# Rotary position: swapping the halves of a head by DMA or by a TensorE product

**Profiler page.** The page is one execution under the profiler, slowest core; times in us unless marked ns, Lnnn a source line. Parts: engine busy times, 40 slices in busy tenths (PEclk is TensorE's granted clock), DMA queues, the critical chain, the costliest instruction groups (busy, mean ns, idle before and its releaser), DMA issues.

```text
span 1934.2 us, 23827 instructions
## 1 busy us (share of the span) xinstructions
PE 1799.9 (93%) x8318; PEld 1420.8 (73%) x8318; DVE 1072.3 (55%) x1819; ACT 914.9 (47%) x1558; POOL 792.4 (41%) x413
## 2 busy tenths in 40 slices
PE   5999995899998399989999999999999999999995
PEld 4777765777777367667788888887776788888884
DVE  4455445999999358874555555223335555555121
ACT  5555543878777234434444444332446444444221
POOL 3222133666676132233344444443442344444441
PEclk9999997999999699999999999999999999999998
DMA  5332324899996222222222222333431223323331
GB/s 187 129 119 77 131 76 148 317 370 363 360 361 246 100 76 68 64 57 64 69 96 98 98 97 90 98 100 94 133 99 45 74 90 98 98 98 95 94 96 54
DMA packets 67130, 252.73 MB, mean 131 GB/s; under 512 B 12813, under 2 KB 16014, under 8 KB 54619
## 3 DMA queue, kind: packets, MB, share of 16 engines
q1 hardware_dynamic: 61962, 243.37, 37.4%
q0 software_dynamic: 5072, 8.11, 1.2%
HBM read 248.05 MB, written 15.29 MB: 136 GB/s over the span
## 4 chain that ended last, share of the span: by engine, by line
PE 53%; ACT 2%; DVE 1%; issue 0%; POOL 0%; DVEq 0%; ACTq 0%
PE ps L202 16%; PE ps L204 16%; PE ps L203 16%; PE ps L509 1%; PE ps L522 1%; PE ps L532 1%; ACT prob L642 1%; PE ps L560 1%; ACT probT L649 0%; PE ps L540 0%; DVE selb L1148 0%; DVE m L1147 0%; POOL ring_wl L269 0%; PE ps L555 0%; DVE fo L2544 0%
## 5 line engine op out<-in xcount | busy, mean ns | idle before, releaser
L269 POOL TENSOR_TENSOR ring_wl<-ring_w,ring_wh 128x1024 fp32r<-128x1024 f32 (+1 forms) x229 | 542.8, 2372 | 944.7 <-ACT ring_wh L261 944.7
L202 PE MATMUL ps<-two_x_high,ring_wh 128*128 128x512 f32 x1064 | 422.2, 397 | 0.0
L203 PE MATMUL ps<-two_x_low,ring_wh 128*128 128x512 f32 x1064 | 414.7, 390 | 0.0
L204 PE MATMUL ps<-two_x_high,ring_wl 128*128 128x512 f32 x1064 | 414.6, 390 | 0.0
L261 ACT CAST ring_wh<-ring_w 128x1024 fp32r<-128x1024 f32 (+1 forms) x229 | 235.1, 1029 | 205.4 <-PE ps L204 204.5
L202 PEld LDWEIGHTS ps<-two_x_high,ring_wh 128*128 128x128 f32 x1064 | 199.9, 188 | 50.1 <-issue 8.3
L203 PEld LDWEIGHTS ps<-two_x_low,ring_wh 128*128 128x128 f32 x1064 | 200.1, 188 | 42.9 <-issue 2.4
L204 PEld LDWEIGHTS ps<-two_x_high,ring_wl 128*128 128x128 f32 x1064 | 200.0, 188 | 42.0
L913 ACT ACTIVATE acc<-ps,param 128x512 f32<-128x512 f32 x88 | 68.6, 780 | 171.9 <-DVE ps L933 171.9
L202 PE MATMUL ps<-hid_high,ring_wh 128*128 128x512 f32 x352 | 136.9, 389 | 0.0
L203 PE MATMUL ps<-hid_low,ring_wh 128*128 128x512 f32 x352 | 136.9, 389 | 0.0
(11 more groups left out here) (311 smaller groups left out, 3323.3 us busy)
## 6 DMA issues: line engine op xcount, KB each, us to landing
ring_w<-in_w_ff_up SPq DMA_DIRECT2D x88, 512.0 KB, 3.6
one_wg<-in_w_gate SPq DMA_DIRECT2D x32, 1024.0 KB, 7.4
one_wu<-in_w_up SPq DMA_DIRECT2D x32, 1024.0 KB, 8.1
one_wd<-in_w_down SPq DMA_DIRECT2D x32, 1024.0 KB, 7.9
ring_w<-in_w_ff_down SPq DMA_DIRECT2D x32, 448.0 KB, 3.3
ring_w<-in_w_da SPq DMA_DIRECT2D x24, 512.0 KB, 3.6
ring_w<-in_w_ff_down SPq DMA_DIRECT2D x16, 512.0 KB, 3.5
ring_w<-in_w_rel SPq DMA_DIRECT2D x12, 512.0 KB, 3.6
```

Source lines behind the costliest of these rows:

```text
L202: mm(out, wh, xh, start=start, stop=False)
L203: mm(out, wh, xl, start=False, stop=False)
L204: return mm(out, wl, xh, start=False, stop=stop)
L269: self.c.nc.gpsimd.tensor_tensor(self.low[s][:, 0:k, :], self.slab[s][:, 0:k, :], self.high[s][:, 0:k, :].bitcast(F32), ALU.subtract).then ...
```

**Timings so far.**

| what | value |
|---|---|
| time, median of three runs | 1935.61 us (1935.6 to 1937.38) |
| profiled execution: its own time, its span | 1936.05 us, 1934.2 us |
| busy: TensorE, VectorE, ScalarE, GpSimd | 93%, 55%, 47%, 41% |
| chain that ended last | TensorE 53%, ScalarE 2%, VectorE 1% |
| swap products (L560) | 13, as 26 matmul records |
| wait of the scores (L509) for VectorE's row maxima (L699), 800 to 970 us | 5.9 us in 2 waits, the longest 5.1 us |
| store of 256 KB of the output, issue to landing | 2.2 us (median of 8) |
| load of a 512 KB weight block, issue to landing | 3.5 to 4.3 us |

**Reference program.**

```python
# cos, sin: 512 x 32 tables of the position's angles
a, b = split(x, 2, axis=-1)
rotated = concatenate([a * cos - b * sin, b * cos + a * sin], axis=-1)

qa = apply_rope(heads(qa, A_HEADS), *rope_h)
ka = apply_rope(heads(ka, A_HEADS), *rope_h)
...
yd = sink_window_gqa(apply_rope(heads(qd, D_HEADS), *rope_h),
                     apply_rope(heads(kd, D_KV_HEADS), *rope_h),
                     heads(vd, D_KV_HEADS), sinks)
```

**Patch.** The permutation loses its sign and the sine table takes it over. SyncE issues four DMAs, SBUF to SBUF, that move each block of 32 partitions of the raw query or key to its partner's place in a new tile `swapped`, queued among the loads of the weight ring. GpSimd multiplies `swapped` with the sine table (it multiplied the raw tile with the cosine table before), VectorE multiplies the projection's bank with the cosine table (before: the swapped bank with the sine table) and adds. TensorE's product for the swap is gone from these rounds; the index heads' own rotation keeps it.

```diff
-            rot[m + HD // 2, m] = -1.0
+            rot[m + HD // 2, m] = 1.0
...
-    put("sin", np.sin(ang).T[p % (HD // 2)])
+    put("sin", np.sin(ang).T[p % (HD // 2)] * np.where(p % HD < HD // 2, -1.0, 1.0)[:, None])
...
+    def swap(self, sp, job):
+
+        for r in range(4, 8):
+            for i in self.parts(r)[:2]:
+                if self.job(r, i) + 6 != job:
+                    continue
+                raw, swapped = self.buf["raw"], self.buf["swapped"]
+                have, swap = ((self.q_raw, self.q_swap), (self.k_raw, self.k_swap))[i]
+                sp.wait_ge(have, r - 3)
+                emit_wait(sp, self.q_half2, r - 3 if i else r - 4)
+                emit_wait(sp, self.k_half2, self.kv(r) - 4)
+                for at in range(0, P, 32):
+                    to = at + 32 if at % 64 == 0 else at - 32
+                    sp.dma_start(swapped[to:to + 32, :], raw[at:at + 32, i, :]).then_inc(swap, 16)
...
             for i in self.parts(r):
+                self.swap(sp, self.job(r, i))
                 self.ring.load(sp, self.job(r, i))
...
-            pool.wait_ge(have, r - 3)
+            pool.wait_ge(swap, 64 * (r - 3))
...
-            nc.gpsimd.tensor_tensor(buf["tmp"][:, i, :], buf["raw"][:, i, :], buf["cosr"][:, :], ALU.mult)\
-              .then_inc(half, 1)
+            nc.gpsimd.tensor_tensor(buf["tmp2"][:, i, :], buf["swapped"][:, :], buf["sinr"][:, :], ALU.mult)\
+              .then_inc(half2, 1)
...
-        def help_fm(r, i):
-            pe.wait_ge((self.q_raw, self.k_raw)[i], r - 3)
-            nc.tensor.matmul(c.bank(4 + i), c.k("rot"), raw[:, i, :], start=True, stop=True)\
-              .then_inc((self.q_help, self.k_help)[i], 1)
...
-            if rope:
-                help_fm(r, 0)
...
-            if rope and kv:
-                help_fm(r, 1)
...
-            dve.wait_ge(helped, r - 3)
+            dve.wait_ge(have, r - 3)
             dve.wait_ge(self.rope_ok, 2)
-            nc.vector.tensor_tensor(tmp2[:, i, :], c.bank(4 + i), buf["sinr"][:, :], ALU.mult).then_inc(half2, 1)
+            nc.vector.scalar_tensor_tensor(out=tmp[:, i, :], in0=c.bank(4 + i), scalar=QK_SCALE if i == 0 else 1.0,
+                                           in1=buf["cosr"][:, :], op0=ALU.mult, op1=ALU.mult).then_inc(half, 1)
...
+                    att[0].swap(sp, i)
                     ring.load(sp, i)
...
+                    att[1].swap(sp, i)
                     ring.load(sp, i)
```

More of the change, by code:

```diff
@@ L384, in __init__ @@
         self.buf, self.biases, self.nth, self.select = buf, biases, nth, select
-        names = ("b_in", "b_ok", "q_raw", "k_raw", "q_help", "k_help", "q_half", "k_half", "q_half2", "k_half2",
+        names = ("b_in", "b_ok", "q_raw", "k_raw", "q_swap", "k_swap", "q_half", "k_half", "q_half2", "k_half2",
                  "q_ok", "k_ok", "v_ok", "scored", "shifted", "expd", "inv_ok", "inv2_ok", "normed", "turned",
                  "copied", "pv_done", "o_high", "o_ok", "sink_ok", "v_copied", "v_turned", "rope_ok")
-        (self.b_in, self.b_ok, self.q_raw, self.k_raw, self.q_help, self.k_help, self.q_half, self.k_half,
+        (self.b_in, self.b_ok, self.q_raw, self.k_raw, self.q_swap, self.k_swap, self.q_half, self.k_half,
          self.q_half2, self.k_half2, self.q_ok, self.k_ok, self.v_ok, self.scored, self.shifted, self.expd,
@@ L481, in turn @@
         def turn(r, i):
-            have, half, ready = ((self.q_raw, self.q_half, self.q_ok), (self.k_raw, self.k_half, self.k_ok))[i]
-            pool.wait_ge(have, r - 3)
+            swap, half2, ready = ((self.q_swap, self.q_half2, self.q_ok), (self.k_swap, self.k_half2, self.k_ok))[i]
+            pool.wait_ge(swap, 64 * (r - 3))
             pool.wait_ge(ready, self.kv(r) if i else r)
             pool.wait_ge(self.rope_ok, 2)
-            nc.gpsimd.tensor_tensor(buf["tmp"][:, i, :], buf["raw"][:, i, :], buf["cosr"][:, :], ALU.mult)\
-              .then_inc(half, 1)
+            nc.gpsimd.tensor_tensor(buf["tmp2"][:, i, :], buf["swapped"][:, :], buf["sinr"][:, :], ALU.mult)\
+              .then_inc(half2, 1)
         for r in range(8):
@@ L565, in tensor @@
             ka = self.kind(r - 1) if attend else None
-            rope, kv = go and self.kind(r) in ROPE, go and not self.shared(r)
+            kv = go and not self.shared(r)
             if go and r <= 1:
@@ L726, in rotated @@
         def rotated(r, i):
-            half, half2, helped, ok, dst = (
-                (self.q_half, self.q_half2, self.q_help, self.q_ok, qT),
-                (self.k_half, self.k_half2, self.k_help, self.k_ok, kT))[i]
-            dve.wait_ge(helped, r - 3)
+            have, half, half2, ok, dst = (
+                (self.q_raw, self.q_half, self.q_half2, self.q_ok, qT),
+                (self.k_raw, self.k_half, self.k_half2, self.k_ok, kT))[i]
+            dve.wait_ge(have, r - 3)
             dve.wait_ge(self.rope_ok, 2)
-            nc.vector.tensor_tensor(tmp2[:, i, :], c.bank(4 + i), buf["sinr"][:, :], ALU.mult).then_inc(half2, 1)
+            nc.vector.scalar_tensor_tensor(out=tmp[:, i, :], in0=c.bank(4 + i), scalar=QK_SCALE if i == 0 else 1.0,
+                                           in1=buf["cosr"][:, :], op0=ALU.mult, op1=ALU.mult).then_inc(half, 1)
             dve.wait_ge(half, r - 3)
@@ L2388, in second_half @@
                              ("kT", [P, T], F32), ("vT", [P, T], F32), ("v", [P, TT, P], F32),
-                             ("raw", [P, 2, T], F32), ("tmp", [P, 2, T], F32), ("tmp2", [P, 2, T], F32),
+                             ("raw", [P, 2, T], F32), ("tmp", [P, 2, T], F32), ("tmp2", [P, 2, T], F32), ("swapped", [P, T], F32),
                              ("prob", [P, 2, PW], F32), ("probT", [P, 2, TT, T], F32), ("btile", [P, 2, PW], F32),
```

**Predicted.** The prediction took TensorE mostly to set the pace where the change acts. From 1935.6 us it took 6.8 us for swap products gone and added 0.8 us for swap latency: 1929.6 us, between 1927.0 and 1934.2.

**Outcome.** Run time stayed within half a per cent, down by 0.24%.

The changed kernel takes 1931.76 us (median of 17 runs), the kernel before on the same chip 1937.07 us (17 runs). The ratio is 0.9976, 95% interval 0.9969 to 0.9984: faster by 0.24%, about 4.7 us of 1937 us (the two medians are 5.3 us apart).

The account below looks back on a forecast made before the run.

Parts of the forecast that it names:

- 4 x 1.71 = 6.8 us: Three "dsa" rounds and the first "sink" round: each loses 1.71 us of TensorE time without its two swap products, 6.8 us together.
- The swap's latency stayed hidden: In the "dsa" rounds the rotated heads are ready about 10 us before their scores, so the swap's latency is hidden.
- The first "dsa" round was forecast to gain nothing: VectorE searches the top keys without a break and TensorE waits 5.1 us for its row maxima: nothing gained.
- the swap product was hidden there: Last three "sink" rounds: the turn after the swap product starts when normalised probabilities come (idle 0.68 us), so nothing is gained.
- the swap's latency would then show in the scores: Last "sink" rounds: the rotated query releases the scores, so a late swap delays them, at most 0.3 us a round.
- the give-back: Time lost again in the last three "sink" rounds: at most 0.3 us late in each, 0.8 us in all.
- the time of the four DMAs: Last "sink" rounds: four transfers take 3 to 3.6 us, reckoned from a 256 KB store landing in 2.2 us; 3.3 us is free.

**Why the prediction was right in its direction and off in two terms.**

**The main cause: TensorE's time in four rounds.** The kernel became 0.24% faster, 4.7 us by its span, because TensorE no longer makes the products that swapped the halves of a rotated head in four rounds where it was what the rest waited for. The rounds of the "dsa" heads after their first, three in all, and the first round of the "sink" heads became 4.91 + 1.72 = 6.63 us shorter, where the prediction had 4 x 1.71 = 6.8 us. With the ten swap products of the full rounds put back as work whose result nobody reads, and the swap still done by DMA, these rounds gave back 6.91 us and the kernel took 1938.66 us beside 1937.51 us of the kernel before. So the gain is TensorE's time and not a shorter wait elsewhere. The swap's latency stayed hidden in these rounds, as the prediction said: none of TensorE's waits there is for a rotated head. Nor did the swaps, queued ahead of weight loads, hold up TensorE: its waits for a weight block are one of 0.4 us in each of the two attention passes, before and after.

**The first "dsa" round was forecast to gain nothing; it gained 0.47 us, and not from TensorE.** The gain stayed with the unused products in place. VectorE sets this round's end: TensorE waited 5.1 us for its row maxima before and 5.5 us after, as the prediction had it. What the prediction missed is that VectorE's own work there got shorter. Its addition to the selection mask took 1.26 us before, while GpSimd made a product beside it, and 0.29 us after, when GpSimd was still waiting for the swapped key; later VectorE itself waits 0.63 us there, and its next search for the top keys starts 0.48 us earlier, counted from the round's first weight split. First the kernel before:

```profile
827.51 1.35 POOL L486 TENSOR_TENSOR tmp<-raw,cosr 128x512 f32<-128x512 f32 x1
...
827.75 1.26 DVE L1153 TENSOR_TENSOR selb<-selb,const 128x128 f32<-128x128 f32 x1
...
831.70 0.55 DVE L1147 MAX8 m<-selb 128x8 f32<-128x384 f32 x1
```

and the kernel after:

```profile
827.81 0.29 DVE L1161 TENSOR_TENSOR selb<-selb,const 128x128 f32<-128x128 f32 x1
...
829.29 1.28 POOL L502 TENSOR_TENSOR tmp<-swapped,sinr 128x512 f32<-128x512 f32 x1 [1.66 <-DMA swapped<-raw]
...
831.27 0.55 DVE L1155 MAX8 m<-selb 128x8 f32<-128x384 f32 x1
```

The addition took 0.29 us in the three variants of the changed kernel too, and this round lasted 31.86 or 31.87 us in them. That the exchange is the gain is read from the traces and was not tried by itself.

**The last three "sink" rounds: the mechanism was right, the size was wrong.** That the swap product was hidden there, behind the wait for the probabilities, held: with it gone TensorE waits up to 1.9 us for them in each round. That the swap's latency would then show in the scores held too. But the give-back was put at 0.8 us in all (at most 0.3 us in each of three rounds, which would make 0.9) and is 2.35 us, 0.59, 0.62 and 1.14 us by round. The term that was mis-sized is the time of the four DMAs, put at 3 to 3.6 us from the raw query because one 256 KB store landed in 2.2 us. GpSimd starts on their result 3.95 us after the raw query, where it started its product after 3.34 us before, so 0.61 us late in a round: the four are issued one after the other, 2.41 us in all, and each lands 2.0 us after its own issue. With one DMA of 256 KB in place of the four, in these rounds alone (it copies the query without swapping its halves), GpSimd's wait of about 0.57 us was gone and the three rounds took 52.79 us, against 55.09 us with four and 52.74 us before the change. With the TensorE product back in these rounds alone they took 52.79 us as well, and the kernel 1929.83 us beside 1937.51 us. The Trainium skill (page DMA: Bandwidth & Descriptors, section Issuing engines are not separate DMA queues) calls the time it takes to initiate a DMA "usually small relative to the DMA itself". For these 64 KB pieces one issue took 0.59 us beside 2.0 us from issue to landing, and four in a row took 2.41 us, longer than one landing: not small here, and the measurement decides.

**What the prediction did not have: the clock in the last round.** Of the 1.14 us that the last "sink" round gave back about 0.5 us is by estimate TensorE's granted clock (1.14 less the 0.6 us of the other two rounds). The clock was 0.71 and 0.67 of full speed in two stretches of the round: it fell from 1.00 (2.4 GHz) to 0.50 (1.2 GHz) for some 3 us within them, and fourteen transposes there took 2.50 us instead of 2.00. Before that TensorE had waited 1.85 us for the probabilities in each of the three rounds, and in the two rounds ahead also 0.53 and 0.56 us for the rotated query. With one DMA per swap the waits for the probabilities were the same, those for the query were gone, and the clock stayed at 1.00. It fell in the changed kernel and in the one with the unused products, which had both waits, and stayed in the one with one DMA, which had only the first, and in the one that filled the time with the product; which of the waits it needs was not separated further.

**The sum.** Forecast: -6.8 + 0.8 = -6.0 us. Measured in the traces: -6.63 - 0.47 + 2.35 = -4.75 us. The gain in the first "dsa" round, which the forecast did not have, made up for part of the give-back. The forecast of 1929.6 us counted from 1935.6 us, the median of three runs; over 17 runs the kernel before took 1937.07 us, so about 1.5 of the 2.2 us between forecast and measurement lie in where it started.

**What to carry to other kernels.**

Work taken from the busiest engine paid here only in the stages where that engine is what is waited for last: 13 products went, the eight of four rounds paid 6.6 us, the other five nothing. The replacement has to be priced in the stage with the least slack, and for several small DMAs the price here was the issues ahead of the last one plus one landing (about 1.8 + 2.0 us), not the landing of their bytes together. A choice per stage was best here: with DMAs where the latency is hidden, and the product in the three rounds where TensorE idles anyway, the eight rounds took 190.90 us in place of 193.21, and the kernel 1929.83 us in place of 1931.76.

**What the runs showed of the hardware.**

- In the last three "sink" rounds a DMA of 64 KB over 32 partitions, SBUF to SBUF, held SyncE's queue for about 0.6 us and landed 2.0 us after its issue; one of 256 KB over 128 partitions held it for about 0.5 us and landed after 2.3 us. In these rounds the number of DMAs cost more than their size.
- The granted clock can differ between executions in a stretch with the same instructions: 0.66 against 0.98 in 3 us before the second "dsa" round, after TensorE had waited 5.5 us for VectorE in both, and the round behind it was 0.9 us longer where the clock was lower.
